# Weight loads from a table: pairs of chunks, 8 KB per partition, in place of single chunks of 4 KB

### Which function is being tuned?

```python
def hybrid_layer(x, ...):
    h = rms_norm(x, norm1_g)
    proj = jnp.einsum('bsd,de->bse', h, w_in)
    ...                                   # short conv mixer, sliding-window attention, gated DeltaNet
    mix = jnp.concatenate([yc, ya, yg], axis=-1)
    x = x + jnp.einsum('bse,ed->bsd', mix, w_out)
    h2 = rms_norm(x, norm2_g)
    hid = jnp.square(jax.nn.relu(jnp.einsum('bsd,df->bsf', h2, w_up)))
    return x + jnp.einsum('bsf,fd->bsd', hid, w_down)
```

### What does the change do?

A table of loads is computed at build time. From chunk 16 up to the last six chunks, two neighbouring chunks whose slots are neighbours become one load of 1 MB with 8 KB per partition, when the first slot is even (counted from the start of its part of the ring). The last slot of the 17, which has no partner, gets single loads, as do the chunks outside that stretch. The host lays the two chunks of a load out so that each partition's 8 KB are contiguous in device memory. A load waits until both its slots are free. The bound on loads under way is now 5 loads in place of 8, counted in loads of either size; ScalarE waits for the load that its chunk came in.

```diff
+RINGS = [(0, 17), (85, 25)]
+FIRST_PAIR, LAST_PAIRS = 16, 6
+
+def slot(c):
+    first, n = [r for r in RINGS if r[0] <= c][-1]
+    return (c - first) % n
+
+def loads_of(chunks):
+    loads, c = [], 0
+    while c < chunks:
+        s = slot(c)
+        whole = s + 1 < RINGS[0][1] or s >= RINGS[0][1]
+        even = (s if s < RINGS[0][1] else s - RINGS[0][1]) % 2 == 0
+        n = 2 if FIRST_PAIR <= c < chunks - LAST_PAIRS and whole and even and slot(c + 1) == s + 1 else 1
+        loads.append(list(range(c, c + n)))
+        c += n
+    return loads
...
-    HI, FLYING = 5, 8
+    HI, FLYING = 5, 5
+    LOADS = loads_of(CHUNKS)
+    LOAD_OF = {c: u for u, cs in enumerate(LOADS) for c in cs}
...
         def raw_value(c):
-            return 16 * (c // FLYING + 1)
+            return 16 * (LOAD_OF[c] // FLYING + 1)
...
-                if c >= FLYING:
-                    sp.wait_ge(raw_loaded[c % FLYING], raw_value(c - FLYING))
-                if slot_free(c) > 0:
-                    sp.wait_ge(chunk_done, slot_free(c))
+                u = LOAD_OF[c]
+                if LOADS[u][0] != c:
+                    continue
+                if u >= FLYING:
+                    sp.wait_ge(raw_loaded[u % FLYING], 16 * (u // FLYING))
+                free = max(slot_free(o) for o in LOADS[u])
+                if free > 0:
+                    sp.wait_ge(chunk_done, free)
...
-                    sp.dma_start(raw(c), weights[c - CPB].rearrange("p (t c) -> p t c", c=P)).then_inc(
-                        raw_loaded[c % FLYING], 16)
+                    n, size = len(LOADS[u]), P * KPC * NB
+                    i = slot(c) - RING
+                    to = landing[:, slot(c):slot(c) + n] if i < 0 else late_landing[:, i:i + n]
+                    source = weights[(c - CPB) * size:(c - CPB + n) * size]
+                    sp.dma_start(to.rearrange("p u j n -> p (u j n)"), source.rearrange("(p x) -> p x", p=P)).then_inc(
+                        raw_loaded[u % FLYING], 16)
...
-                act.wait_ge(raw_loaded[c % FLYING], raw_value(c))
+                act.wait_ge(raw_loaded[LOAD_OF[c] % FLYING], raw_value(c))
```

More of the change, by code:

```diff
@@ L63, in build @@
     CPB = KT // KPC
-    RINGS = [(0, 17), (85, 25)]
     RING = RINGS[0][1]
-    HI, FLYING = 5, 8
+    HI, FLYING = 5, 5
+    CHUNKS = w_kv.shape[0] + weights.shape[0] // (P * KPC * NB)
+    LOADS = loads_of(CHUNKS)
+    LOAD_OF = {c: u for u, cs in enumerate(LOADS) for c in cs}
     TAIL_END = 10 * (D // P // KPC)
@@ L91, in build @@
     C_LAST_QUAD = C_MLP - NCB * CPG
-    CHUNKS = weights.shape[0] + CPB
     PER = CPB + NHB * CPG
@@ L344, in conv_dst @@
             return {"gk": gdn_k[i], "gq": gdn_q[i], "gv": gdn_v}[BLOCKS[b][0]]
-        def slot(c):
-            first, n = [r for r in RINGS if r[0] <= c][-1]
-            return (c - first) % n
         def raw_value(c):
-            return 16 * (c // FLYING + 1)
+            return 16 * (LOAD_OF[c] // FLYING + 1)
         def slot_free(c):
@@ L1523 @@
                     parts.append(chunks_of(down[(f - 1) * NB:f * NB, n * NB:(n + 1) * NB]))
-        shared.append({"w_kv": np.ascontiguousarray(w_kv), "weights": np.concatenate(parts),
+        tiles = [t for part in parts for t in part]
+        first = w_kv.shape[0]
+        loads = [cs for cs in loads_of(first + len(tiles)) if cs[0] >= first]
+        weights = np.concatenate([np.concatenate([tiles[c - first] for c in cs], axis=1).reshape(-1) for cs in loads])
+        shared.append({"w_kv": np.ascontiguousarray(w_kv), "weights": weights,
                        "cols": np.ascontiguousarray(np.concatenate(
```

### Where does the old version spend its time?

One profiled execution on the slowest core, in us unless ns is written; L12 is line 12 of the kernel. 1 busy time (PEld: TensorE's weight loads), 2 busy tenths in 40 slices (PEclk: granted clock), 3 DMA queues, 4 the chain that ended last, 5 costly groups with the idle time before them and its releaser, 6 DMA issues.

```text
span 639.1 us, 7464 instructions; the slowest of 8 cores (632.5 to 639.1 us)
## 1 busy us (share of the span) xinstructions
PE 534.5 (84%) x2478; PEld 398.4 (62%) x2478; DVE 519.2 (81%) x618; ACT 428.3 (67%) x548; POOL 68.6 (11%) x91
## 2 busy tenths in 40 slices
PE   3899887898899898688799689998987778778876
PEld 3787675787688666467686476665654445455544
DVE  3787867677975879978689899999988878788875
ACT  4856457715353977368578778888867767677664
POOL 1298131011100300311000000000000000000000
PEclk9999998898999999889899979999999999989999
DMA  8999877444336678998799989999999999999993
GB/s 231 330 329 319 220 240 263 132 136 147 123 133 190 227 209 276 321 350 261 227 270 322 345 280 330 347 317 333 346 313 342 345 306 347 339 318 342 324 328 135
DMA packets 50214, 175.72 MB, mean 275 GB/s; under 512 B 5472, under 2 KB 8064, under 8 KB 50176
## 3 DMA queue, kind: packets, MB, share of 16 engines
q1 hardware_dynamic: 49120, 172.38, 82.3%
q10 hardware_dynamic: 1056, 2.86, 2.1%
HBM read 174.94 MB, written 0.28 MB: 274 GB/s over the span
## 4 chain that ended last, share of the span: by engine, by line
DMA 43%; PE 25%; DVE 19%; ACT 7%; issue 5%; POOL 1%; ACTq 0%; SPq 0%; DVEq 0%
DMA landing<-in_weights 27%; DMA late_landing<-in_weights 12%; DVE ring L806 9%; PE main L1144 5%; PE main L1145 4%; PE main L1146 4%; ACT w_hi L516 4%; DMA buf<-gate_rows 2%; PE main L1150 2%; DVE gdn_k L978 1%; PE main L1151 1%; DMA landing<-in_w_kv 1%; PE side L1411 1%; PE side L1402 1%; DVE h_hi L806 1%
## 5 line engine op out<-in xcount | busy, mean ns | idle before, releaser
L806 DVE TENSOR_TENSOR ring<-landing,w_hi 128x1024 fp32r<-128x1024 f32 x247 | 307.6, 1271 | 70.7 <-ACT w_hi L516 69.5
L516 ACT ACTIVATE w_hi<-landing 128x1024 fp32r<-128x1024 f32 x247 | 254.2, 1054 | 54.2 <-DMA landing<-in_weights 31.4
L1150 PE MATMUL side<-w_hi,h_own 128*128 128x512 f32 x256 | 113.1, 442 | 29.6 <-DVE ring L806 12.6
L1144 PE MATMUL main<-w_hi,h_hi 128*128 128x512 f32 (+1 forms) x224 | 91.6, 409 | 23.1 <-DVE ring L804 11.7
L1150 PEld LDWEIGHTS side<-w_hi,h_own 128*128 128x128 f32 x256 | 49.5, 193 | 74.2 <-DVE ring L806 35.2
L1150 PE MATMUL main<-w_hi,mix 128*128 128x512 f32 x192 | 82.8, 431 | 7.3 <-DVE ring L806 3.7
L516 ACT ACTIVATE w_hi<-late_landing 128x1024 fp32r<-128x1024 f32 x73 | 75.1, 1054 | 18.3 <-DMA late_landing<-in_weights 16.4
L1146 PE MATMUL main<-w_hi,h_lo 128*128 128x512 f32 (+1 forms) x224 | 86.5, 386 | 0.0
L1145 PE MATMUL main<-ring,h_hi 128*128 128x512 f32 (+1 forms) x224 | 86.4, 386 | 0.0
L1151 PE MATMUL side<-ring,h_own 128*128 128x512 f32 x170 | 68.5, 403 | 0.0
L1144 PEld LDWEIGHTS main<-w_hi,h_hi 128*128 128x128 f32 x224 | 44.0, 196 | 35.2 <-issue 14.0
(11 more groups left out here) (259 smaller groups left out, 658.0 us busy)
## 6 DMA issues: line engine op xcount, KB each, us to landing
landing<-in_weights SPq DMA_DIRECT2D x247, 512.0 KB, 11.9
late_landing<-in_weights SPq DMA_DIRECT2D x73, 512.0 KB, 12.3
landing<-in_w_kv SPq DMA_DIRECT2D x8, 272.0 KB, 10.1
buf<-in_x_t SPq DMA_DIRECT2D x4, 512.0 KB, 10.0
buf<-gate_rows ACTq DMA_DIRECT2D x4, 512.0 KB, 7.7
x_sb<-in_x_own_t ACTq DMA_DIRECT2D x1, 512.0 KB, 8.6
out<-buf SPq DMA_DIRECT2D x2, 128.0 KB, 1.7
band<-in_mask ACTq DMA_DIRECT2D x1, 128.0 KB, 6.9
```

Source lines behind the costliest of these rows:

```text
L516: act.activation(high(c), raw(c), ACT.Copy).then_inc(hi_ready, 1)
L806: dve.tensor_tensor(low(c), raw(c), high(c).bitcast(F32), ALU.subtract).then_inc(lo_ready, 1)
L1144: pe.matmul(o, hi, w_h, start=k == 0, stop=False)
L1150: pe.matmul(tiles(bank, CT), left, w_h, start=first, stop=False)
```

### How fast was the old version?

| What | Value |
|---|---|
| Time, median of 3 runs | 645.96 us |
| The profiled execution, its own time | 641.19 us |
| Its span on the slowest core (core 1) | 639.1 us |
| TensorE, VectorE, ScalarE busy | 84%, 81%, 67% of the span |
| Moved by DMA | 175.72 MB, mean 275 GB/s |
| Packets | 50214, of which 50176 are under 8 KB |
| Chain of waits that ended last, by engine | DMA 43%, TensorE 25%, VectorE 19%, ScalarE 7% |

### What was expected?

The prediction took weight loads to bound the kernel from about 378 to 631 us. From 646 us it took off 3.5 us for fewer packets and added 0.5 us for slot waits: 643 us, range 632 to 649 us.

### Did it help?

New time over old: 0.9949, so faster.

| | Kernel before | Changed kernel |
|---|---|---|
| Time, median of 9 runs each | 646.71 us | 644.67 us |
| Ratio, 95% interval | | 0.9949 [0.9929, 0.9969] |

The change makes the kernel 0.5% faster: 3.3 us by the ratio, between 2.0 and 4.6 us. Every ratio and every mean span in this text leaves out the executions in which one die ran longer at a lower granted clock (of the nine after the change, the one of 656.63 us), so a ratio can differ from that of the medians, which is 0.3% here. The execution that was profiled after the change took 644.79 us, the one before 641.19 us, so the spans of the two pages (642.7 and 639.1 us) stand the other way round from the medians.

What follows compares the result with a forecast made beforehand.

Steps and rivals of the forecast that it cites:

- The kernel is bound by loads from 378 us to the last landing near 631 us: From about 378 to 631 us the chain of waits is only weight loads; the change can gain only in these 253 us.
- Bytes under way (4 to 5 MB) add nothing: In the load-bound stretch, 5 MB under way in place of 4 MB gain nothing, since the DMA engines are never idle.
- Half of the packets is the only gain: In the load-bound stretch, 8 KB packets cost less than two of 4 KB: an estimated 3 us, entered as 3.5 us.
- the best stretch: Stretch of the load-bound part at 345 GB/s; raising the mean of 331 to it would save 4%, 10 us.
- Most of the limit is the memory behind the engines: In the load-bound stretch, memory that does not care for packets sets most of the limit, leaving a quarter to a third.
- Waiting for two free slots costs about 0.5 us: Where slots are the limit, a pair needs two and the lead shrinks: under 1 us once, entered as 0.5 us.
- The rival, that lumps of 1 MB starve ScalarE and VectorE for good (650 us): Between 380 and 470 us both engines wait for lumped loads and never catch up, costing 4 us; slower had chance 0.18.

### Why was the prediction right, and which terms were off?

The main cause of the outcome: in the last 250 us the kernel is bound by how fast weights come from device memory, and packets of 8 KB come faster than packets of 4 KB. The rate there rose from a mean of 331.0 to 337.1 GB/s, and the time fell by 0.5% (ratio 0.9949 [0.9929, 0.9969]; medians 646.71 and 644.67 us). With the same loads of 1 MB cut into 4 KB packets again, the rate was 332.5 GB/s and the ratio 1.0005 [0.9981, 1.0029]; on that same chip loads of 1 MB with 8 KB packets, only four of them under way, gave 0.9925 [0.9897, 0.9952]. With the packet's size the length of the run in device memory changed too, and the two were not separated.

- **The kernel is bound by loads from 378 us to the last landing near 631 us.** Right for the kernel before: the chain of its slowest core holds nothing but loads from 378.5 to 627.3 us, and its DMA engines' busy share from 420 us on is 1.00. In the changed kernel the run of loads begins only at 394 us on the slowest core (388 to 396 us on the others, 380 to 385 us before), with VectorE and TensorE in the chain ahead of it. So a gain over all of the 253 us is an upper bound.
- **Bytes under way (4 to 5 MB) add nothing.** Right. Ten single loads in place of eight took 1.0003 [0.9982, 1.0023] of the time at 330.75 GB/s, and only made each load's way from issue to landing longer (11.9 to 14.5 us). Pairs with four loads under way, 4 MB, kept the whole gain (0.9925).
- **Half of the packets is the only gain, a quarter to a third of what the best stretch would give.** The mechanism was right, the size somewhat low. A quarter to a third of 10 us is 2.5 to 3.3 us, yet the sum used 3.5 us. Of the 14 GB/s between the mean of 331 and the best stretch of 345, the forecast was 3.5 to 4.7 GB/s; it was 6.1, or 44%. 253 us at 331.0 GB/s take 248.4 us at 337.1 GB/s, so this term is up to 4.6 us. The share itself had no source in the trace, so that the forecast of 3 us in all lies so near the measured 3.3 us is partly luck. With loads of 1 MB in 4 KB packets 1.5 GB/s of the 6.1 remained from 420 to 620 us, but nothing from 420 to 600 us (332.4 GB/s, as before the change), so no part of the gain is shown to come from fewer loads.
- **Most of the limit is the memory behind the engines.** Supported, not shown. With only four loads of 1 MB under way, core 2 issued its last load at 611 us and its mean rate from 600 to 620 us fell to 279 GB/s; that of core 3, its neighbour in the pair, rose from 340 to 357 GB/s at the same busy share. So the two share a part of the limit. That this part does not care for packets is not shown.
- **Waiting for two free slots costs about 0.5 us.** Open. The measured 3.3 us (2.0 to 4.6) is 1.3 us less than the 4.6 us, but the interval reaches that far. In the changed kernel the arrivals by 400 us are 99.5 MB against 100.5 MB before, 1 MB or 3 us late at 337 GB/s, which would explain more than that. The other traces have the same sign but less of it: 99.7 to 100.0 MB with early pairs in three other kernels (loads of 1 MB in 4 KB packets, four loads under way, early pairs alone), 100.3 and 100.6 MB without them in two (pairs from chunk 136 on, ten single loads under way). Yet pairs up to chunk 135 alone, which show the same lag in their trace, took 0.9988 [0.9956, 1.0020] of the time, and pairs from chunk 136 on alone, without the lag, 0.9945 [0.9916, 0.9974], no better than the full change. By the mean span of the cores, early pairs alone cost 0.3 us, with a standard error of 0.4 us. A loss above 0.2%, 1.3 us, is outside the interval; whether there is one below it, such as the 0.5 us, stays open.
- **The rival, that lumps of 1 MB starve ScalarE and VectorE for good (650 us).** It didn't happen. VectorE was busy 169.67 us of the 200 us from 420 us on, before 171.60 us, while the DMA engines stayed at 1.00 busy: VectorE had time to spare and the DMA engines had none. All that is seen of the rival is the later start of the run of loads, with VectorE in the chain up to 392 us.

The Trainium skill, page "DMA: Bandwidth & Descriptors", section "Why small descriptors are slow (HBM only)", gives a fixed cost of about 3 cycles per packet on a bus of 32 bytes. By it, as an estimate, a 4 KB packet takes 128 + 3 cycles and an 8 KB one 256 + 3, which is 1.2% less per byte. The runs have the same sign and a like or larger size: 332.5 to 337.1 GB/s is 1.4%, but from two traces that need not be of one chip; on one chip, from 420 to 600 us, 332.4 GB/s with 4 KB packets stand against 339.6 and 339.9 GB/s with 8 KB packets, 2.2%. So this cost per packet may not be all of it, and that it is this bus that costs the time is not shown by any run here.

The Trainium skill, page "HBM Reference", section "Specifications (TRN2)", puts a core's share of the memory at about 358 GB/s when both cores of a pair stream. The traces stay below it while all cores load: 326 to 341 GB/s for one core from 420 to 600 us.

### What carries over to other kernels?

Once the DMA engines are busy all the time, more bytes under way bought nothing here, but fewer and larger packets still did: 4 KB to 8 KB per partition gave 1.8% of rate between the traces before and after, and 2.2% and 3% between other kernels with the one and the other on two chips, and that times the length of the stretch that is bound by loads bounds the gain in time (4.6 us against 3.3 us measured). Pay for it by a host layout that makes the run contiguous, and isolate it by a kernel with the same loads and the old layout. Where loads wait for free slots instead, larger ones gained nothing that was measured (0.9988 [0.9956, 1.0020] with pairs there alone), and a pair waits for its second slot. Two more habits help to read such small effects: end the window of a mean rate before the first core runs out of loads, and compare the mean span of all cores beside the slowest one.

### What was not expected of the hardware?

Chips differ: single loads of 4 KB packets ran at 330 to 332 GB/s on all cores in the traces of the kernel before and of the one with ten loads under way, but on another chip, in the kernel with pairs up to chunk 135 alone, at 326 to 328 GB/s. The kernel before took 649.53 us there, against 643.64 us on the chip of the ten loads. The larger packet doesn't hide this: from 420 to 600 us packets of 8 KB came at 336.5 GB/s on the slower chip (in the changed kernel), and at 339.6 and 339.9 GB/s on the other (with four loads under way, and with pairs from chunk 136 on).

The two cores of a pair share a part of the limit. With pairs from chunk 136 on, core 3 issued its last load at 608 us, core 2 its last at 620 us. From 600 to 620 us they ran at these rates, core 2 first:

```profile
600.00:620.00 20.00, 16.05 (x66) 10.48 (x64) 16.99 (x17) 14.84 (x16) 0.00 (x0) 1.00 1.00 364
...
600.00:620.00 20.00, 14.93 (x60) 9.57 (x60) 17.78 (x19) 14.11 (x15) 0.00 (x0) 1.00 0.73 249
```

Both ran at 340 GB/s from 420 to 600 us. So core 2's DMA engines, just as busy by their share, moved 7% more once their neighbour's had less to do: a busy share of 1.00 doesn't mean that the engines themselves are the limit.

Which core is the slowest is partly set near 70 us by a load of 512 KB from another queue, ScalarE's. The chain of waits of the slowest core has, in the kernel before,

```profile
68.55 3.62 DMA gate_rows<-half
72.19 0.35 ACTq L605
72.57 11.78 DMA buf<-gate_rows
```

and in the changed kernel

```profile
66.36 5.41 DMA gate_rows<-half
71.79 0.35 ACTq L632
72.17 14.21 DMA buf<-gate_rows
```

This load spreads a few rows over all partitions while the weights stream. Its longest landing is 8.4 to 11.8 us by core before and 9.2 to 14.2 us after, but also 8.3 to 15.0 us in the kernel with pairs only from chunk 136 on, whose loads are single at that time, so no run ties it to the pairs. In seven of the eight traces (the eighth ran at a granted clock near 0.8) the cores with the longer landing tend to have the longer span, with a correlation of 0.55 to 0.88 over the eight cores. So a scatter of some us in the slowest core goes with it, as large as the change's whole effect; that it causes it was not tested. In the two chains above, the stretch from the first of these loads to the landing of the second takes 15.8 us before and 20.0 us after, 4.2 us more, where the two profiled spans differ by 3.6 us.
